# Experts 25 to 29 in the rolled loop of a routed FFN, with whole transfers; the residual's products moved to experts 3 and 4

## What was changed

The loop gets one more step: experts 25 to 29 run in it on every engine, and nothing is written out between the loop and the last pair. `FINE` follows: only the last pair's matrices (90 to 95) are halved at the end, so matrices 81 to 89 come whole, each refill is issued after the whole of the old product, and TensorE waits once per product. Experts 25 and 26 had whole transfers already. The residual's four products move from the (no longer written out) experts 25 to 28 to the written-out experts 3 and 4 of the first round: two behind the scatter of each.

```
-STEPS = E // UNROLL - 1
+STEPS = E // UNROLL
...
-        FINE = E - 5
+        FINE = E - 2
...
                 scatter(y_e, pickT, fresh=first).then_inc(rows_added, 1)
-                if isinstance(r, int) and isinstance(step, int) and 0 <= j - UNROLL * STEPS < 2 * NT:
-                    add_residual(*divmod(j - UNROLL * STEPS, 2))
+                if isinstance(r, int) and isinstance(step, int) and j >= UNROLL - NT:
+                    for half in range(2):
+                        add_residual(j - (UNROLL - NT), half)
```

## The program it belongs to

```
h = rmsnorm(x)                                   # x: 256 x 1024, float32
comb = softmax over the top 4 of 32 experts      # 256 x 32, zero where not chosen
for e in range(32):
    g = minimum(h @ w_gate[e] + b_gate[e], 7)    # w_gate, w_up, w_down: 32 x 1024 x 1024, float32
    u = clip(h @ w_up[e] + b_up[e], -7, 7)
    act = (u + 1) * (g * sigmoid(1.702 * g))
    out += comb[:, e] * (act @ w_down[e] + b_down[e])
return x + out
```

## Baseline

| | |
|---|---|
| median of 3 runs | 1081.58 us (1081.13 to 1081.6) |
| profiled execution | 1081.56 us, its span 1079.8 us |
| PE busy | 1046.8 us, 97% of the span |
| ACT, DVE, POOL busy | 198.7, 275.2, 29.5 us |
| DMA mean over the span | 402 GB/s, 433.75 MB |
| DMA in the slices from 216 us to 1053 us | 423 to 433 GB/s |

### One profiled run, no edit

How to read it: one execution, slowest core, us unless ns; L and a number is a source line. 1 busy time by engine, 2 the same in 40 slices (tenths; PEclk the granted TensorE clock), 3 DMA queues, 4 the chain that set the end, 5 groups by cost and what they waited for, 6 DMA issues and landing times.

```text
span 1079.8 us, 12181 instructions
## 1 busy us (share of the span) xinstructions
PE 1046.8 (97%) x5114; PEld 445.4 (41%) x5114; DVE 275.2 (25%) x560; ACT 198.7 (18%) x347; POOL 29.5 (3%) x41
## 2 busy tenths in 40 slices
PE   9999999999999999999999999999999999999997
PEld 5889984333333333333333333333333333333332
DVE  6876753111111111111111111111111111111121
ACT  4657532111111111111101111101111011110111
POOL 0070020000000000000000000000000000000000
PEclk9999999999999999999999999999999999999999
DMA  9835999999999999999999999999999999999996
GB/s 322 297 102 182 385 392 383 386 428 427 433 432 432 433 429 430 430 433 432 430 432 432 432 432 432 432 432 430 432 431 433 432 431 429 425 428 427 427 423 280
DMA packets 37810, 433.75 MB, mean 402 GB/s; under 512 B 5093, under 2 KB 7690, under 8 KB 19978
## 3 DMA queue, kind: packets, MB, share of 16 engines
q1 hardware_dynamic: 37280, 432.64, 95.7%
q10 hardware_dynamic: 490, 0.56, 0.1%
HBM read 432.14 MB, written 1.05 MB: 401 GB/s over the span
## 4 chain that ended last, share of the span: by engine, by line
PE 64%; DMA 26%; ACT 4%; DVE 4%; issue 0%; SPq 0%; DVEq 0%
PE ps L1031 45%; DMA ring<-in_exp_w_up 21%; PE ps L936 4%; DMA arena<-in_exp_w_up 4%; PE ps L983 3%; PE ps L683 2%; ACT arena L1337 2%; PE ps L685 2%; PE ps L684 2%; DVE ring_r L1523 2%; PE ps L977 2%; PE ps L1039 1%; DMA ring<-in_w_in 1%; ACT ring_r L1199 1%; PE ps L945 0%
## 5 line engine op out<-in xcount | busy, mean ns | idle before, releaser
L1031 PE MATMUL ps<-ring,arena 128*64 128x512 f32 x2432 | 540.9, 597 | 11.1 <-DMA ring<-in_exp_w_up 11.0
L1031 PEld LDWEIGHTS ps<-ring,arena 128*64 128x64 f32 x2432 | 167.9, 137 | 336.3 <-issue 314.0
L1031 PE MATMUL ps<-arena 128*64 128x512 f32 x640 | 143.9, 601 | 4.1 <-DMA arena<-in_exp_w_up 3.4
L1799 DVE TENSOR_SCALAR arena<-ps 128x512 f32<-128x512 f32 x30 | 20.7, 692 | 465.3 <-PE ps L1031 465.3
L1337 ACT COPY arena<-ps 128x512 f32<-128x512 f32 x32 | 33.5, 1047 | 262.9 <-PE ps L936 262.9
L1031 PEld LDWEIGHTS ps<-arena 128*64 128x64 f32 x640 | 44.4, 138 | 89.7 <-issue 82.3
L1812 DVE TENSOR_SCALAR arena<-ps 128x512 f32<-128x512 f32 x31 | 21.4, 692 | 184.1 <-PE ps L1031 184.1
L983 PE MATMUL ps<-arena 64*128 64x512 f32 x256 | 63.9, 616 | 0.0
L1376 ACT COPY arena<-ps 128x256 f32<-128x256 f32 x30 | 11.2, 372 | 279.4 <-PE ps L983 279.4
L936 PE MATMUL ps<-arena 128*64 128x512 f32 x256 | 60.6, 593 | 0.0
L683 PE MATMUL ps<-ring_r 128*128 128x256 f32 (+1 forms) x192 | 59.6, 310 | 0.6 <-DVE arena_r L1611 0.3
(11 more groups left out here) (231 smaller groups left out, 665.7 us busy)
## 6 DMA issues: line engine op xcount, KB each, us to landing
ring<-in_exp_w_up SPq DMA_DIRECT2D x19, 4096.0 KB, 35.8
ring<-in_exp_w_down SPq DMA_DIRECT2D x18, 4096.0 KB, 35.2
ring<-in_exp_w_gate SPq DMA_DIRECT2D x18, 4096.0 KB, 36.5
ring<-in_exp_w_up SPq DMA_DIRECT2D x10, 2048.0 KB, 40.4
ring<-in_exp_w_down SPq DMA_DIRECT2D x10, 2048.0 KB, 39.4
ring<-in_exp_w_gate SPq DMA_DIRECT2D x10, 2048.0 KB, 41.7
arena<-in_exp_w_gate SPq DMA_DIRECT2D x5, 4096.0 KB, 36.5
arena<-in_exp_w_down SPq DMA_DIRECT2D x5, 4096.0 KB, 37.9
```

Source lines behind the costliest of these rows:

```text
L1031: last = mm(ps[BLOCK * to:BLOCK * (to + 1), bank, :], src[:, c, half, :], moved, start=(fresh and half == 0 and c == 0), stop=(half == 1 a ...
```

## Forecast, written ahead of the run

The end was taken to be set by a race: transfers deliver, TensorE follows on their heels. Terms 0 + 0.73 + 0 on the profiled span of 1079.8 gave 1080.53, or 1082.3 us; range 1080.4 to 1083.9.

## Measured

About level: a run takes 0.19% more time than it did.

Ten runs of the changed kernel have a median of 1083.83 us (1082.3 to 1085.1), ten of the kernel before 1081.59 (1080.98 to 1082.65): ratio 1.0019, 95% interval [1.0011, 1.0027]. That is 2.2 us or 0.19% slower, at the border of what can be told from no change, and 1.5 us above the 1082.3 forecast. The profiled execution took 1082.74 us, its span 1081.0; it is 0.4 us from the forecast. So that execution went nearly as worked out, and half of the ten didn't: five of the ten lie at 1082.3 to 1083.31 (mean 1082.8), five at 1084.35 to 1085.1 (mean 1084.6), none between.

A forecast was written before the change was run, and what follows sets the result against it.

The forecast's parts named there:

- Part 1: Experts 25 and 26, whole before and after, only move into the loop; one more turn costs 0.
- Rival D: At the loop's exit, expert 29's end, the last pair's code must first be fetched: 1084.8 us; chance 0.08.
- Part 2a: Transfers of experts 27 to 29, whole instead of halves, gain 1.44 us.
- Rival B: Transfers gain nothing; expert 29's up matrix lands at 1001.86 as before: 1083.7 us; chance 0.12.
- Part 2b: Without halves TensorE starts expert 29's up product 2.24 us later; 1.51 of waits go: end +0.73 us.
- rival C: Transfers alone set the end and TensorE's late start at expert 29 is swallowed: 1080.1 us; chance 0.10.
- Part 3: The residual's four products, moved to experts 3 and 4, cost 0; 3.4 us if the refills' cover were gone.
- Rival E: Refills behind experts 3 and 4 run dry, all landings shift by up to 3.4 us: 1085.7; chance 0.03.
- The sum: Over the whole kernel, 0 + 0.73 + 0 on the profiled execution: span 1080.53, time 1082.3 us.

The follow-up runs named there:

- whole_written: The changed kernel with experts 25 to 29 written out again behind the loop, transfers whole, residual at experts 3 and 4: 1083.85 us, ratio 1.0019.
- whole_filled: whole_written with the bias product made five times instead of once in front of the up products of experts 25 to 29: 1083.08 us, ratio 1.0016.
- residual_only: The kernel before with only the residual's four products moved to experts 3 and 4: 1081.62 us, ratio 0.9999.

## Review

### Why the prediction was right, and where it fell short

- **Part 1, the loop's turn at no cost:** right. The changed kernel's gate products of experts 25 and 30 follow the scatter as always: 876.42 - 874.07 = 2.35 us across the jump back, 1020.41 - 1018.07 = 2.34 across the loop's end, and no instruction packet is read from 460 to 1025 us. Rival D is out. By the Trainium skill's rule ("Runtime: NRT & Kernel Launch", "Instruction fetch mechanics") a taken branch out of the window would stall for a fetch; the trace shows no such stall at these jumps.
- **Part 2a, the transfers gain 1.44 us:** right in size (116.55 us in the changed kernel, 118.00 before) and in where it comes from: halves cost 0.07 us a matrix, some 0.6 for nine, and the rest are jumps, which no profile with the loop had there. That an instruction packet causes a jump is likely, since none came without one, and not tested: whole_written carried the same four packets without a jump. Rival B is out.
- **Part 2b, the head start is worth more than that:** right. In the first profile up29 is 2.33 us later, waits of 1.53 are gone, and 0.80 arrives at the last scatter. Every wait named in the prediction went, and rival C with them.
- **Part 3, the residual costs and brings nothing:** right, by the experiment with it alone. The refill at 294.06 instead of 292.51 was covered; the first wait for an up matrix moved from expert 16 to 18. Rival E is out.
- **The sum was 1.5 us short at the median.** The step that fell short is the chain from up29 to the end, for which I took the old trace's durations and so a full clock: the sum has no term for a fall of the clock behind the new wait at up29. In the kernel before, the last full waits stood at up25 and up26, and TensorE then ran ahead of whole landings: up29 began at 998.18, 3.7 us before its second half landed. The changed kernel waits 1.72 us in front of expert 29, and that is the one place where the fall of the clock that follows some waits isn't made up for by the next wait. It costs 1.69 us there, in one of the four profiles of the changed kernel and in whole_written's: two of the five with this wait. The trace of the kernel before had it to be read, and I looked only at the mean of the span: windows of 4 us show 0.57 at 680 and 0.79 at 736 to 744, both behind a wait.

```profile
680.00:684.00 4.00, 4.00 (x12) 1.19 (x14) 0.01 (x1) 0.00 (x0) 0.00 (x0) 0.57 0.99 426
736.00:740.00 4.00, 2.28 (x8) 0.76 (x9) 2.25 (x6) 0.63 (x1) 0.00 (x0) 0.79 0.99 426
740.00:744.00 4.00, 4.00 (x18) 1.26 (x16) 0.00 (x0) 0.00 (x0) 0.00 (x0) 0.79 1.01 434
```

That the range held is luck: its upper end stood for another mechanism (B), and the median came 0.07 us below it. 0.80 at the last scatter and two fifths of 1.69 make 1.5 us of the 2.2 measured. The rest, 0.7, is within the interval of 1.2 to 2.9 us; whether it is chance, more frequent falls or something else isn't shown, and whole_filled, without a fall in its three profiles, still has a median 1.6 us above the kernel before.

### What to carry to other kernels

Where a stream of transfers sets the pace and the compute follows, whole transfers make the stream a little faster and the follower later: what counts is what comes after the last full wait. Here halving the last matrices and leaving the earlier ones whole took the loss back, without a measurable gain over the kernel before. Work taken off an engine that waits for transfers gave nothing. And a wait isn't only its own length: read the granted clock in short windows behind each wait, and ask for every one what would absorb a slow stretch after it.

### What the hardware showed that I had not expected

- The clock falls behind some waits and not others. In the first profile of the changed kernel eight up products from 709 to 1001 us stood behind a full wait, 1.7 us without a matmul each time; three were followed by a fall (738, 796, 855), five were not (709, 913, 942, 971, 1001). In all fourteen profiles, from 640 to 1003 us, 45 of 90 idle times of TensorE of 1.4 us and more were followed by a fall, and none of 21 of 0.7 to 1.3 us. A fall uses up the next expert's wait (0.34 us before the load instead of 2.03), so falls in successive experts weren't seen.
- A fall doesn't start at the end of the wait but up to 1.2 us later, at instants with a spacing of their own. In residual_only, four falls follow waits that end at 709.08, 767.38, 825.64 and 883.93, 58.28 us apart. The windows of 0.1 us below hold the start of the first and the fourth: by their clocks of 0.86 and 0.76, between 1 and 0.5, they began at 709.97 and 884.05, three times 58.03 us apart.

```profile
709.90:710.00 0.10, 0.10 (x3) 0.00 (x1) 0.00 (x0) 0.00 (x0) 0.00 (x0) 0.86 1.52 655
884.00:884.10 0.10, 0.10 (x2) 0.10 (x4) 0.08 (x1) 0.00 (x0) 0.00 (x0) 0.76 1.53 655
```

  So each fall comes 0.25 us sooner behind its wait than the one before, from 0.89 us at the first to 0.12 at the fourth; in the other profiles the next full wait behind such a series has none. That reads as a phase: whether up29 is hit would depend on where its wait ends against these instants. No run here tests it.
- The changed kernel's transfers reach expert 18 at 679.11 to 679.99 us in four executions and then keep 29.14 us per expert to within a hundredth. The early difference arrives at the end: 679.28 and 679.99 became last scatters at 1073.02 and 1073.78 in the third and second of its further profiles.
